# The first pair of each up-projection: from sixteen plain block products to eight plain ones and seven of the fast scheme

**Profile.** The page is one execution under the profiler, slowest core; times in us unless marked ns, Lnnn a source line. Parts: engine busy times, 40 slices in busy tenths (PEclk is TensorE's granted clock), DMA queues, the critical chain, the costliest instruction groups (busy, mean ns, idle before and its releaser), DMA issues.

```text
span 1809.3 us, 33419 instructions
## 1 busy us (share of the span) xinstructions
PE 1788.5 (99%) x13885; PEld 1748.4 (97%) x13885; DVE 1249.1 (69%) x1852; ACT 716.9 (40%) x1215; POOL 96.5 (5%) x127
## 2 busy tenths in 40 slices
PE   7999999999999999999999999999999999999999
PEld 6998888999999999999999999999999999999999
DVE  6357775467776666878686884776666687868674
ACT  6333332246433333524243447743333352424331
POOL 1200000140000000000000132200000000000000
PEclk9999999999999999999999999999999999999999
DMA  6310111322344434744444212144443474444422
GB/s 212 103 45 26 36 36 54 99 84 90 126 151 153 142 132 163 272 173 156 148 161 168 97 58 81 52 157 145 149 153 139 155 275 156 166 144 165 167 96 97
DMA packets 138680, 234.44 MB, mean 130 GB/s; under 512 B 6833, under 2 KB 85089, under 8 KB 134785
## 3 DMA queue, kind: packets, MB, share of 16 engines
q1 hardware_dynamic: 135040, 222.99, 35.6%
q0 software_dynamic: 3200, 9.21, 1.8%
q10 hardware_dynamic: 288, 0.09, 0.0%
HBM read 161.07 MB, written 71.47 MB: 129 GB/s over the span
## 4 chain that ended last, share of the span: by engine, by line
PE 93%; ACT 2%; DVE 2%; issue 1%; DMA 1%; POOL 0%; ACTq 0%; SPq 0%; DVEq 0%; POOLq 0%
PE out L874 19%; PE out L876 19%; PE out L875 19%; PE scores L876 5%; PE scores L875 5%; PE scores L874 5%; PE turned L876 5%; PE turned L875 5%; PE turned L874 5%; PE turned L1057 1%; PE scores L1005 1%; PE turned L1039 1%; PE out L1333 1%; DMA wide<-in_w_up 1%; ACT b_hi L1751 0%
## 5 line engine op out<-in xcount | busy, mean ns | idle before, releaser
L876 PE MATMUL out<-b_hi,ring 128*128 128x268 f32 (+1 forms) x2048 | 585.0, 286 | 0.0
L874 PE MATMUL out<-b_hi,ring 128*128 128x268 f32 (+1 forms) x2048 | 584.2, 285 | 0.8 <-ACT keep_a L1638 0.8
L875 PE MATMUL out<-b_lo,ring 128*128 128x268 f32 (+1 forms) x2048 | 584.6, 285 | 0.0
L1587 ACT ACTIVATE ring<-wide 128x512 fp32r<-128x512 f32 x360 | 218.6, 626 | 533.7 <-DVE wide L2282 216.6
L874 PEld LDWEIGHTS out<-b_hi,ring 128*128 128x128 f32 x2048 | 385.8, 188 | 1.5 <-DVE ring L2293 1.4
L876 PEld LDWEIGHTS out<-b_hi,ring 128*128 128x128 f32 x2048 | 385.3, 188 | 0.0
L875 PEld LDWEIGHTS out<-b_lo,ring 128*128 128x128 f32 x2048 | 385.2, 188 | 0.0
L2293 DVE TENSOR_TENSOR ring<-wide,ring 128x512 fp32r<-128x512 f32 x360 | 245.2, 689 | 130.5 <-ACT ring L1587 129.7
L874 PE MATMUL out<-act_hi,w_hi 128*128 128x352 f32 (+2 forms) x656 | 220.2, 336 | 10.1 <-DVE act_lo L2008 8.1
L875 PE MATMUL scores<-b_lo,ring 128*128 128x268 f32 (+1 forms) x784 | 223.8, 285 | 0.0
L875 PE MATMUL turned<-b_lo,ring 128*128 128x268 f32 (+1 forms) x784 | 223.8, 285 | 0.0
(11 more groups left out here) (221 smaller groups left out, 2598.6 us busy)
## 6 DMA issues: line engine op xcount, KB each, us to landing
wide<-in_w_up SPq DMA_DIRECT2D x32, 1024.0 KB, 6.0
wide<-in_w_down SPq DMA_DIRECT2D x32, 1024.0 KB, 5.1
b_full<-h_dram SPq DMA_DIRECT2D x28, 1072.0 KB, 5.0
b_full<-h_dram SPq DMA_DIRECT2D x28, 1056.0 KB, 5.6
h_dram<-hid SPq DMA_DIRECT2D x64, 268.0 KB, 2.1
h_dram<-hid SPq DMA_DIRECT2D x64, 264.0 KB, 2.2
h_dram<-hid SPq DMA_DIRECT2D x16, 804.0 KB, 3.7
h_dram<-hid SPq DMA_DIRECT2D x16, 792.0 KB, 3.8
```

The costliest lines, as they stand in the source:

```text
L874: nc.tensor.matmul(out, lhs[0], rhs[0], start=first, stop=False, skip_group_check=skip)
L875: nc.tensor.matmul(out, lhs[0], rhs[1], start=False, stop=False, skip_group_check=skip)
L876: return nc.tensor.matmul(out, lhs[1], rhs[0], start=False, stop=last, skip_group_check=skip)
L1587: nc.scalar.activation(cells(ring, n, 0), left_source(U, q), ACT.Copy).then_inc(left_hi, 1)
```

**Old kernel.**

- time, median of 3: 1809.11 us
- profiled execution: 1811.12 us, its span 1809.3 us
- PE busy: 1788.5 us, 99% of the span, 13885 matmuls
- DVE (VectorE) busy: 1249.1 us, 69%
- ACT (ScalarE) busy: 716.9 us, 40%
- granted TensorE clock: 0.999 of full speed
- chain that ended last: PE 93%, ACT 2%, DVE 2%, issue 1%, DMA 1%

**Computes.**

```python
def sqrelu_mlp(x, w_up, w_down):
    return jnp.square(jax.nn.relu(x @ w_up)) @ w_down     # w_up 1024 x 4096, w_down 4096 x 1024

x = x + sqrelu_mlp(rmsnorm(x, norm_mlp[layer]), w_up[layer], w_down[layer])
```

**Modification.** In the first pair of each layer unit a keeps eight plain products, but B12 is no longer an operand: A11 and A21 are multiplied by T1, and what they made with B11 is copied aside and added (A11 B12 = A11 B11 + A11 T1). Unit b takes the seven products. PE's order becomes: a A11 B11, a A21 B11, a A12 B21, a A22 B21, b A11, b A12, a A12 B22, a A22 B22, a A11 T1, b T1, b T2, a A21 T1, b T3, b B22, b T4. The high and low parts of B12 are no longer made; those of T1 and T2 are needed within the pair, and unit b's S1 to S4 as well. The operands' places in memory, the copies, the stores and the order of the weight loads follow. The diff, cut to its core:

```diff
@@ -82,8 +82,9 @@
 NORM_PIECES = {1: PIECES_OUT, 3: ((16, 328), (328, 544), (544, 857), (857, NT))}
 STAT_PIECES = {1: PIECES_OUT, 3: ((16, 328), (328, 643), (643, 857), (857, NT))}
 PIECE_TILES = (3, 6, 8, 10)
-PLAIN = (0, 1)
-PLAIN_LEFTS = 9
+MIXED_LEFTS = 11
+PLAIN_ORDER = (A11, A12, "A21", A22)
+SEVEN_ORDER = (A11, A12, S1, S2, S3, S4, A22)
 ORDER, LAST_ORDER = (0, 1, 2, 3, 4, 5, 6), (0, 1, 2, 3, 4, 6, 5)
 
 
...
@@ -293,7 +296,7 @@
 
 
 
-        places = {B11: (0, 1), B21: (2, 3), T2: (10, 11), T1: (6, 4), T3: (12, 13), B22: (8, 9), T4: (7, 5)}
+        places = {B11: (0, 1), B21: (2, 3), T2: (10, 11), T1: (12, 4), T3: (13, 6), B22: (8, 9), T4: (7, 5)}
         b_hi, b_lo, b_full, b_spare = {}, {}, {}, {}
         for r, (hi, lo) in places.items():
             b_hi[r], _ = place(f"b_hi{r}", [P, 4, HALF_COLS], F32R, region + hi * SLOT)
...
@@ -650,20 +639,22 @@
                 for u in range(2):
                     store_hidden(U + u, 3, 4, STORED.index(T4), t4_made, t4_stored)
 
-            def plain_pair(a):
+            def mixed_pair(a):
                 b = a + 1
                 if a:
                     sp.wait_ge(x_kept, 128)
-                for U in (a, b):
-                    store_hidden(U, 0, 1, STORED.index(B11), h11_made, h11_stored)
-                    store_hidden(U, 3, 4, STORED.index(B21), h21_made, h21_stored)
-                for U, q in ((b, A22), (a, "A11 again")):
-                    sp.wait_ge(left_ready, plain_no(U, q) + 1)
-                    load_wide(U + 2)
+                sp.wait_ge(left_ready, block_no(a, A22) + 1)
+                load_wide(a + 2)
+                store_hidden(a, 0, 1, STORED.index(B11), h11_made, h11_stored)
+                store_hidden(a, 3, 4, STORED.index(B21), h21_made, h21_stored)
+                store_hidden(b, 0, 1, STORED.index(B11), h11_made, h11_stored)
+                sp.wait_ge(left_ready, block_no(b, A22) + 1)
+                load_wide(b + 2)
                 store_hidden(a, 2, 3, STORED.index(B22), h22_made, h22_stored)
+                store_hidden(a, 0, 3, STORED.index(T1), ts_made, ts_stored)
                 store_hidden(b, 2, 3, STORED.index(B22), h22_made, h22_stored)
-                store_hidden(a, 0, 3, STORED.index(T1), ts_made, ts_stored)
                 store_hidden(b, 0, 3, STORED.index(T1), ts_made, ts_stored)
+                store_hidden(b, 3, 4, STORED.index(B21), h21_made, h21_stored)
...
@@ -1158,89 +1147,54 @@
                         rhs = [b_hi[q][:, k, cols], b_lo[q][:, k, cols]]
                         begin = k == 0 and q in (0, 1, 3)
                         ins_ = product(out[:, piece, :], lhs, rhs, begin, k == 3, q not in (0, 1, 3))
-                ins_.then_inc(products, 1)
-
-            def plain_product(U, q, r, out, begin, midway=None, pieces=(0, 1)):
-
...
-                L, slot = U // UNITS, ring_slot(plain_no(U, q))
-                pe.wait_ge(left_ready, plain_no(U, q) + 1)
-                if q == A11 and r == B11 and L:
-                    pe.wait_ge(win_added, 18 + 2 * (U % 2))
-                for piece in pieces:
-                    if q == A11 and r == B11 and L == 0:
-                        pe.wait_ge(out_freed, M_MLP0 - 2 * (U % 2) - 1 + piece)
-                    if r == "B12":
-                        pe.wait_ge(b12_lo, 2 * plain_count(L) + 1 + piece)
-                    else:
-                        pe.wait_ge(right_lo[r], hi_count(r, U) - 1 + piece)
+                ins_.then_inc(done, n_done)
+
+            def plain_product(U, q, r, out, begin, midway=None):
+
+                L, slot = U // UNITS, ring_slot(block_no(U, q))
+                pe.wait_ge(left_ready, block_no(U, q) + 1)
+                for piece in range(2):
+                    if q == A11 and r == B11:
+                        pe.wait_ge(*((win_added, 18) if L else (out_freed, M_MLP0 - 1 + piece)))
+                    pe.wait_ge(right_lo[r], hi_count(r, U) - (1 - piece if r in (B11, B21, B22) else 0))
                     if piece and midway:
                         midway()
                     cols = slice(NP[L] * piece, NP[L] * (piece + 1))
-                    at_ = T3 if r == "B12" else r
                     for k in range(4):
                         lhs = [ring[:, slot, part, P * k:P * (k + 1)] for part in range(2)]
-                        rhs = [b_hi[at_][:, k, cols], b_lo[at_][:, k, cols]]
+                        rhs = [b_hi[r][:, k, cols], b_lo[r][:, k, cols]]
                         ins_ = product(out[:, piece, 0:NP[L]], lhs, rhs, begin and k == 0, k == 3, not begin)
                 return ins_
 
-            def first_rows(a):
-
-                for U in (a, a + 1):
-                    x, w = acc_x[U % 2], acc_w[U % 2]
-                    ins_ = plain_product(U, A11, B11, x, True, (lambda: stats(1, 3)) if U == a else None)
-                    if U == a:
-                        ins_.then_inc(products, 1)
-                    plain_product(U, A12, B21, x, False).then_inc(opened, 1)
-                    if U > a:
-                        pe.wait_ge(log_made, 4)
-                    plain_product(U, "A21", B11, w, True)
-                    plain_product(U, A22, B21, w, False).then_inc(opened, 1)
-
-            def first_rows_by_columns(a):
-
-                b = a + 1
-                x, w = acc_x, acc_w
-                plain_product(a, A11, B11, x[0], True, pieces=(0,))
-                plain_product(a, A12, B21, x[0], False, pieces=(0,))
-                pe.wait_ge(states_added, 1)
-                plain_product(a, "A21", B11, w[0], True, pieces=(0,))
-                plain_product(a, A22, B21, w[0], False, pieces=(0,))
-                stats(3, 2)
-                plain_product(b, A11, B11, x[1], True, pieces=(0,))
-                plain_product(b, A12, B21, x[1], False, pieces=(0,))
-                plain_product(a, A11, B11, x[0], True, pieces=(1,)).then_inc(products, 1)
-                plain_product(a, A12, B21, x[0], False, pieces=(1,)).then_inc(opened, 1)
-                stats(3, 3)
-                plain_product(a, "A21", B11, w[0], True, pieces=(1,))
-                plain_product(a, A22, B21, w[0], False, pieces=(1,)).then_inc(opened, 1)
-                plain_product(b, A11, B11, x[1], True, pieces=(1,))
-                plain_product(b, A12, B21, x[1], False, pieces=(1,)).then_inc(opened, 1)
-                pe.wait_ge(log_made, 10)
-                plain_product(b, "A21", B11, w[1], True)
-                plain_product(b, A22, B21, w[1], False).then_inc(opened, 1)
-
-            def plain_pair(a):
+            def mixed_pair(a):
                 b, L = a + 1, a // UNITS
+                x, w = acc_x[0], acc_w[0]
+                plain_product(a, A11, B11, x, True, None if L else (lambda: stats(1, 3))).then_inc(opened, 1)
                 if L:
-                    first_rows_by_columns(a)
-                else:
-                    first_rows(a)
+                    pe.wait_ge(states_added, 1)
+                plain_product(a, "A21", B11, w, True).then_inc(opened, 1)
+                pe.wait_ge(acc_read[0], read_no(0, a))
+                plain_product(a, A12, B21, x, False).then_inc(opened, 1)
+                if L:
+                    stats(3, 2)
+                pe.wait_ge(acc_read[2], read_no(2, a))
+                plain_product(a, A22, B21, w, False).then_inc(opened, 1)
+                one_product(b, 0, (lambda: stats(3, 3)) if L else None, opened)
+                one_product(b, 1, None, opened)
                 pe.wait_ge(acc_read[1], read_no(1, a))
-                plain_product(a, A12, B22, acc_x[0], True).then_inc(products, 1)
+                plain_product(a, A12, B22, x, True)
                 pe.wait_ge(acc_read[3], read_no(3, a))
-                plain_product(a, "A21", "B12", acc_w[0], True).then_inc(products, 1)
-                plain_product(a, A22, B22, acc_w[0], False).then_inc(products, 1)
-                plain_product(a, "A11 again", "B12", acc_x[0], False).then_inc(opened, 1)
-                pe.wait_ge(acc_read[1], read_no(1, b))
-                plain_product(b, A11, "B12", acc_x[1], True).then_inc(products, 1)
-                pe.wait_ge(acc_read[3], read_no(3, b))
-                plain_product(b, "A21", "B12", acc_w[1], True)
-                plain_product(b, A12, B22, acc_x[1], False).then_inc(products, 2)
-                plain_product(b, A22, B22, acc_w[1], False).then_inc(products, 2)
+                plain_product(a, A22, B22, w, True)
+                plain_product(a, A11, T1, x, False).then_inc(products, 2)
+                one_product(b, T1, None, opened)
+                one_product(b, T2, None, opened)
+                plain_product(a, "A21", T1, w, False).then_inc(products, 6)
+                for q in (T3, B22, T4):
+                    one_product(b, q)
 
             def pair(a):
-                if is_plain(a):
-                    plain_pair(a)
+                if is_mixed(a):
+                    mixed_pair(a)
```

(310 more changed lines are left out.)

**After the run.** About level: a run takes 0.18% more time than it did.

The changed kernel takes 1813.2 us (median of 22 runs, 1811.53 to 1814.3) against 1809.66 us (median of 22 runs, 1808.4 to 1811.2): ratio 1.0018, 95% interval [1.0012, 1.0024], so 0.18% slower by that ratio; the medians are 3.5 us apart. The profiled execution took 1811.66 us, with a span of 1809.9 us; it is one of the fastest of the 22.

A forecast was written before the change was run, and what follows sets the result against it. TensorE was taken to bound the kernel, starved by VectorE's operand run: layer 1 +5.4 us, B11 some +0.7, layer 0 -1, together about +5 us, giving 1814.5 us. Range 1808 to 1819 us.

The forecast's parts named there:

- The gain: First pair of each layer: one block product of 2.95 us saved, 5.9 us together, if TensorE stays fed.
- Layer 1: First pair of layer 1: stalls for T1 and unit b's T2 product, less the product saved, make +5.4 us.
- waits of 5.3 us for T1: Layer 1's first pair: T1 ready at 1170.9 us, TensorE through eight earlier products at 1165.6, a stall of 5.3 us.
- 3 us before unit b's T2 product: Layer 1's first pair: that product is reached at 1176.8 us and can start at 1179.8, 3 us more.
- VectorE's side: First pairs: one VectorE run from the T1 difference, 8.8 us to T1's low part, about 17.7 to S2's.
- TensorE's side: Layer 1's first pair: TensorE ends eight products at about 1165.6 us and reaches unit b's T2 product at 1176.8.
- the 0.7 us for B11: Layer 1's first pair: B11's second column piece, wanted within the first product, adds a stall of some 0.7 us.
- Layer 0: First pair of layer 0: T1 in time, a stall of 2 us for T2 with S2, so -1 us.
- a wait of 2 us before unit b's T2 product: Layer 0's first pair: T2 with S2 ready at 443.8 us against 442 on TensorE, a stall of 2 us.
- a late weight load for the second pair: Second pair: a weight load coming late would add 1 to 3 us; no chance of its own given.

**Why the prediction was right.**

**Main cause.** The changed kernel is 3.5 us slower because in layer 1 TensorE runs out of right operands: VectorE needs 17.6 us in one run to make T1, T2, T3, T4, the low parts of T1 and T2 and unit b's left blocks, and that run starts only behind the last norm piece and B22's low parts, 21 us into the pair. With three of the four differences reduced to 2 columns in layer 1 alone (the rest of those operands left out), and nothing else changed, the kernel took 1807.02 us instead of 1813.2; with the weight sums moved back behind T1's low part as well, 1806.8 us, 2.9 us under the kernel before (1809.71 us).

**The gain, right.** A product was put at 2.95 us, two at 5.9. The changed kernel has 48 matmuls fewer, and a product without a wait takes 2.94 us in layer 1.

**Layer 1, right in cause, with sizes off.** The pair was forecast 5.4 us longer, from waits of 5.3 us for T1 and 3 us before unit b's T2 product less the 2.95 us of the saved one, and 0.7 us were added for B11. Measured +5.6 us (48.43 to 53.99). What made this come out is VectorE's side: its run to S2's low part says when the T2 product can start, 38.8 us after the pair's first product by the forecast, 38.65 measured, and five products follow, which with a last wait of 0.45 us took 15.3 us. T1's low part was forecast at 29.9 us after the first product and came at 29.8.

TensorE's side was forecast less well: it reached T1 after 26.2 us, not 24.6, because of waits for low parts of B11 (0.3 us, where 0.7 had been allowed) and B22 (0.5 us), what such waits cost beyond their idle time, and the statistics products. So the wait for T1 was 3.6 us, not 5.3. The second was 1.1 us and not 3, because TensorE came to it late: the prediction had no term for the clock. After the 3.6 us wait the granted clock dropped to 1.2 GHz, and the A11 T1 product took 4.50 us, 1.6 us more than at full clock. Neither error moved the T2 product's start, for the same reason: what TensorE loses before it, it no longer waits, so long as that is less than the wait. That holds for the 0.7 us for B11 too, which the prediction added on top of both waits although a delay ahead of T1 only shortens the wait for T1.

As a sum for the pair: 5.9 us idle; 1.6 us of half clock; about 0.8 us for five waits, since a matmul lasts 0.28 us and the next one otherwise starts 0.12 us after it, so that a wait costs 0.16 us more than its idle time; 0.3 us because the first step after a wait is 0.20 us and not 0.12; less 2.9 us for the product. That is 5.7 against the 5.6 us measured.

**Layer 0, right.** Forecast -1 us: a product less, and a wait of 2 us before unit b's T2 product. The pair went from 48.63 to 47.52 us, -1.1 us, with a wait of 0.9 us before that product and one of 0.4 us before the last, which was not forecast. VectorE's side was right again: the T2 product started 32.0 us after the pair's first, where 31.8 was forecast. TensorE got there after 31.1 us, not 30, so its wait was half as long.

**The number and the chances.** The prediction's terms add up to 5.35 + 0.7 - 1 = 5.05 us, which from 1809.11 us gives 1814.2; it wrote 1814.5. It forecast a loss of 5.4 us and 3.5 were measured. A slowdown of over 0.2% was given 0.62 and one within 0.2% 0.27; the measured 0.18% lies in the second, less likely class, though its interval reaches 0.24%. The cause and the direction came out as forecast, the class given the highest chance did not.

**Why the two waits can't be added.** The first wait is hidden behind a second limit: unit b's T2 product can't start before S2's low part is made, whatever happened earlier. Moving the three weight sums behind T1's low part cut the wait for T1 from 3.6 to 1.9 us and lengthened the next from 1.1 to 4.4; the T2 product started at 38.8 us as before, and the kernel took 1814.52 us, 1.3 us more. What stays of the first wait is where the clock drops: behind the first wait the slow stretch is absorbed by the wait for S2, behind the second it is paid in full (a pair of 56.4 us instead of 54.0 in the profiles). In the kernel with T3 and T4 reduced to 2 columns the second wait went; the median fell by 1.4 us to 1811.77, but in its profile a longer half-clock stretch filled the place of that wait and the T2 product started no earlier.

**The side that was missed.** The prediction named a late weight load for the second pair as 1 to 3 us more. It didn't come; the second pair became shorter. Up to the same product of the second pair, the kernel before took 30.27 and 30.24 us (layers 0 and 1), the changed one 29.67 and 29.41. Its waits for a copy of an accumulator are gone, 0.4 us each and, with what a wait costs beyond its idle time, about 0.55 us; the other 0.3 us in layer 1 have no cause on record. That is 1.4 us back in both layers together. With the 0.7 us for B11 that should not have been added, it is about the distance between the loss forecast, 5.4 us, and the 3.5 measured. The distance between 1814.5 and 1813.2 us looks smaller only because the kernel before was put at 1809.11 us, from 3 runs, and its median over 22 runs is 1809.66.

The ledger by stretches is -1.1 - 0.6 + 5.6 - 0.8 = +3.1 us, against 3.5 us between the medians. It comes from one execution of each kernel, and the changed kernel's was 1.5 us under its median, so it says where the loss sits and not that a typical run has the same sizes.

**Why the two profiled spans differ by 0.6 us only.** The pair of layer 0 starts at 409.5 us of the span after and at 412.0 before, in stages that the change does not touch. Of these 2.5 us, 1.1 had already come up at 198 us. The others come up in the attention stage, where at 204 to 212 us the execution before had a mean clock of 0.79, the one after 1.00:

```profile
204.00:212.00 8.00, 5.61 (x29) 4.71 (x29) 2.71 (x7) 3.13 (x11) 0.00 (x0) 0.79 0.19 66
```

```profile
204.00:212.00 8.00, 6.72 (x44) 5.76 (x46) 3.84 (x14) 3.13 (x11) 0.00 (x0) 1.00 0.11 46
```

The first row is the kernel before, the second the changed one. Of the six kernels profiled, two had this stretch, though none of the edits touches that stage. So the two spans are not to be subtracted; stretches between the same products and the medians of many runs are. The books agree: 3.1 us lost behind the start of the pair, less 2.5 before it, are the 0.6 us between the spans.

**What the clock did.** In the trace a matmul of 264 columns follows the one before after 0.22 us at the lower level and 0.12 us at the upper. The Trainium skill, TensorE: Matmul & The Clock Gate, section "Back-to-back issue gap", gives N / 1.2 ns for a single matmul of N columns at the lower level, which is 220 ns and agrees. For the upper level it gives N / 2.4 + 2.5 ns, 112.5 ns, and says that in a stream of weight loads and matmuls both set the spacing; here each matmul has its own weight load, 24 take 2.94 us, and the measured 0.1225 us decides. The same page, in "HAM oscillation — how this bites in real kernels", says that waits for data between groups of matmuls can bring TensorE back to the lower clock each time; the trace agrees, with the drop after the wait of 3.6 us, though that wait was for VectorE and the page's are for transfers.

**What to carry to other kernels.**

Where TensorE is always busy, a product saved counts only if the engine that prepares its operands has time just there: add up that engine's operations in issue order from its last outside release, and compare each product's earliest start with TensorE's arrival. Waits inside one such run don't add up; the last limit counts, and moving work within the run shifts a wait and doesn't remove it. Add a term for the clock after a long wait: here, after waits of 3.6 and 4.4 us, a product cost 1.6 to 2.5 us more than at full clock, and that costs least in front of another wait.

**What was not expected of the hardware.**

After waits of 0.9 to 1.9 us in these pairs the clock stayed full; after 3.6 us and after 4.4 us it was at 1.2 GHz. The cost of the same wait was not the same each time: behind the same 3.6 us wait, the A11 T1 product took 4.50 us in the changed kernel's profile and 5.40 us, at a mean clock of 0.50, in the kernel with T3 and T4 reduced:

```profile
1166.80:1172.20 5.40, 5.40 (x24) 5.40 (x25) 3.58 (x5) 1.29 (x2) 0.00 (x0) 0.50 0.13 50
```

Runs of the changed kernel spread over 2.8 us, with a granted clock of 0.997 to 0.999 over the span; those with T1, T3 and T4 reduced spread over 2.1 us with 0.999 to 1.000. The kernel before has the same spread of 2.8 us, so the spread is not the work of these waits alone.
